# A macaron block with FFN, attention and HGRN2 mixer: conditioning columns formed from row sums, and two sets of transfers given other places

**Profiler page.** The page is one execution under the profiler, slowest core; times in us unless marked ns, Lnnn a source line. Parts: engine busy times, 40 slices in busy tenths (PEclk is TensorE's granted clock), DMA queues, the critical chain, the costliest instruction groups (busy, mean ns, idle before and its releaser), DMA issues.

```text
span 2510.9 us, 41806 instructions; the slowest of 8 cores (2491.7 to 2510.9 us)
## 1 busy us (share of the span) xinstructions
PE 2433.5 (97%) x13314; PEld 1162.1 (46%) x13314; DVE 1389.4 (55%) x2535; ACT 927.2 (37%) x1649; POOL 206.2 (8%) x292
## 2 busy tenths in 40 slices
PE   4998999999999999999999999999999999999998
PEld 2444444444444444444444444444444444444444
DVE  5752466544385386386386386386486476434243
ACT  2311411223344444444444445444444434222221
POOL 1001100000100100100100100100101001000000
PEclk9999999999999999999999999999999999999999
DMA  9999899869589789789699656666665755865663
GB/s 265 230 249 236 233 209 230 235 195 305 163 232 232 226 227 235 228 220 230 224 206 258 210 193 205 210 196 210 218 201 187 231 164 176 285 210 189 218 192 122
DMA packets 136306, 545.20 MB, mean 217 GB/s; under 512 B 16416, under 2 KB 18720, under 8 KB 123552
## 3 DMA queue, kind: packets, MB, share of 16 engines
q1 hardware_dynamic: 120688, 440.20, 55.0%
q0 software_dynamic: 6192, 43.00, 13.2%
q10 hardware_dynamic: 9216, 59.33, 7.7%
HBM read 516.78 MB, written 94.37 MB: 243 GB/s over the span
## 4 chain that ended last, share of the span: by engine, by line
PE 83%; DMA 13%; DVE 2%; issue 1%; SPq 1%; ACT 0%; DVEq 0%; POOL 0%; ACTq 0%; POOLq 0%
PE psum_all L558 21%; PE psum_all L574 20%; PE psum_all L598 20%; DMA fw<-wf_s 5%; PE psum_all L627 4%; PE psum_all L724 4%; PE psum_all L620 4%; DMA wf_s<-fw 4%; DMA fw<-w_ffn 3%; PE psum_all L636 2%; PE psum_all L504 1%; DMA stg<-w_cond 1%; PE psum_all L638 1%; DMA mw<-wm_s 1%; PE psum_all L612 1%
## 5 line engine op out<-in xcount | busy, mean ns | idle before, releaser
L598 PE MATMUL psum_all<-fw,act 128*128 128x512 bf16 x2288 | 539.8, 384 | 28.0 <-DMA fw<-wf_s 16.8
L558 PE MATMUL psum_all<-hF,fw 128*128 128x512 bf16 x2288 | 542.5, 380 | 3.6 <-DMA fw<-wf_s 2.2
L574 PE MATMUL psum_all<-hF,fw 128*128 128x512 bf16 x2288 | 541.0, 379 | 0.0
L906 ACT ACTIVATE tg<-psum_all 128x512 f32<-128x512 f32 x352 | 210.0, 597 | 699.4 <-PE psum_all L558 682.1
L1174 DVE SCALAR_TENSOR_TENSOR tg<-tg,psum_all 128x512 f32<-128x512 f32 x352 | 240.9, 684 | 281.6 <-ACT tg L906 278.9
L598 PEld LDWEIGHTS psum_all<-fw,act 128*128 128x128 bf16 x2288 | 220.4, 99 | 295.0 <-issue 55.3
L558 PEld LDWEIGHTS psum_all<-hF,fw 128*128 128x128 bf16 x2288 | 218.5, 98 | 258.8 <-issue 13.7
L574 PEld LDWEIGHTS psum_all<-hF,fw 128*128 128x128 bf16 x2288 | 218.0, 98 | 253.7 <-issue 6.9
L1180 DVE SCALAR_TENSOR_TENSOR act<-tg,psum_all 128x512 bf16<-128x512 f32 x352 | 241.0, 685 | 74.4 <-PE psum_all L574 68.2
L1191 DVE TENSOR_TENSOR ob<-psum_all,G 128x512 f32<-128x512 f32 x112 | 74.8, 686 | 143.9 <-ACT tg L913 143.2
L913 ACT ACTIVATE tg<-psum_all 128x512 f32<-128x512 f32 x128 | 75.9, 599 | 182.1 <-PE psum_all L598 165.3
(11 more groups left out here) (162 smaller groups left out, 2389.0 us busy)
## 6 DMA issues: line engine op xcount, KB each, us to landing
fw<-wf_s SPq DMA_DIRECT2D x320, 512.0 KB, 7.6
mw<-wm_s ACTq DMA_DIRECT2D x53, 1024.0 KB, 10.0
fwe<-wf_s SPq DMA_DIRECT2D x96, 512.0 KB, 4.5
stg<-w_cond SPq DMA_DIRECT2D x36, 1024.0 KB, 20.2
xre<-x SPq DMA_DIRECT2D x40, 512.0 KB, 15.5
wf_s<-w_ffn POOLq DMA_DIRECT2D x17, 1024.0 KB, 16.4
fw<-w_ffn POOLq DMA_DIRECT2D x32, 512.0 KB, 14.3
wf_s<-fw SPq DMA_DIRECT2D x32, 512.0 KB, 20.2
```

Of the source, the lines that this page charges most:

```text
L558: mt = P.matmul(bank(b), lhsT=w3[:, kk, 0:128], rhs=h[:, kk, :], start=(kk == 0), stop=(kk == 7))
L574: mt = P.matmul(bank(b + 1), lhsT=w3[:, kk, 128:256], rhs=h[:, kk, :], start=(kk == 0), stop=(kk == 7))
L598: mt = P.matmul(bank(tt), lhsT=acts[i][:, f, tt * 128:(tt + 1) * 128], rhs=wt[:, (f - f0) * 512:(f - f0 + 1) * 512], start=(f == 0), stop= ...
L906: A.activation(out=tg[(gi - 1) % 2][:], in_=bank(2 * (p % 2)), func=AF.Tanh, scale=0.5).then_inc(s_tanh, 1)
```

**Old kernel.**

| what | value |
|---|---|
| time, median of 3 runs (lowest, highest) | 2516.13 us (2511.61, 2576.36) |
| the profiled execution's own time | 2511.9 us |
| its span on the slowest core (all cores) | 2510.9 us (2491.7 to 2510.9) |
| TensorE (PE) busy | 2433.5 us, 97% of the span |
| VectorE (DVE) busy | 1389.4 us, 55% |
| ScalarE (ACT) busy | 927.2 us, 37% |
| granted TensorE clock, core 1, mean | 0.995 |
| PE idle before L598 (second products), all releasers | 28.0 us |
| of it for loads of second-product chunks from the copy / from w_ffn | 16.8 us / 6.1 us |
| one 128x1024 f32 VectorE operation out of PSUM (L1321) | 1225 ns |
| DMA engines' busy share, 125 to 188 us / 188 to 251 us | 1.02 / 0.95 |

**Reference program.**

```python
c_act = jax.nn.silu(c)
mod = (c_act @ w_cond[layer] + b_cond[layer])[:, None, :]      # (B, 1, 9 * 1024)
sh1, sc1, gt1, sh2, sc2, gt2, sh3, sc3, gt3 = jnp.split(mod, 9, axis=-1)
h = _rmsnorm(x, norm_pre[layer, 0]) * (1.0 + sc1) + sh1        # half-step FFN 1
y = _swiglu(h, ffn_w_in[layer, 0], ffn_w_out[layer, 0])        # 1024 -> 2 * 2816 -> 1024
x = x + 0.5 * gt1 * _rmsnorm(y, norm_post[layer, 0])
h = _rmsnorm(x, norm_pre[layer, 1]) * (1.0 + sc2) + sh2        # token mixer
y = _token_mixer(h, w_mix_in[layer], w_mix_out[layer], ...)
x = x + gt2 * _rmsnorm(y, norm_post[layer, 1])
h = _rmsnorm(x, norm_pre[layer, 2]) * (1.0 + sc3) + sh3        # half-step FFN 2
y = _swiglu(h, ffn_w_in[layer, 1], ffn_w_out[layer, 1])
x = x + 0.5 * gt3 * _rmsnorm(y, norm_post[layer, 2])
```

**Change tried.** Shift and scale of the mixer and of the second FFN (vectors 3, 4, 6, 7) are summed by the two row products of 512 columns that the gates used already; VectorE multiplies the 128x1024 rows by the identity and reduces each group of 128 to get the column layout. The steps at which pieces of w_cond are summed (and, with them, loaded) change for six vectors. The 17 casts of the second FFN's weights go to other steps: steps 0 to 21 are first products, 22 and above second products.

```diff
-        (4, [(0, "g", 16), (0, "g", 18), (0, "g", 20), (0, "o", 2)], (0, "o", 8), (0, "o", 9)),
-        (3, [(0, "o", 12), (0, "o", 14), (0, "o", 16), (0, "o", 18)], (0, "o", 20), (0, "o", 21)),
-        (5, [(1, "g", 4), (1, "g", 6), (1, "g", 8), (1, "g", 10)], (1, "g", 11), (1, "g", 12)),
-        (7, [(1, "g", 13), (1, "g", 15), (1, "g", 17), (1, "g", 19)], (1, "g", 20), (1, "g", 21)),
-        (6, [(1, "o", 0), (1, "o", 3), (1, "o", 6), (1, "o", 9)], (1, "o", 10), (1, "o", 11)),
-        (8, [(1, "o", 12), (1, "o", 15), (1, "o", 18), (1, "o", 21)], (1, "o", 22), (1, "o", 23))):
+        (4, [(0, "g", 13), (0, "g", 15), (0, "g", 17), (0, "g", 19)], (0, "g", 20), (0, "g", 21)),
+        (3, [(1, "g", 1), (1, "g", 3), (1, "g", 5), (1, "g", 7)], (1, "g", 8), (1, "g", 9)),
+        (5, [(1, "g", 10), (1, "g", 12), (1, "g", 14), (1, "g", 16)], (1, "g", 17), (1, "g", 18)),
+        (7, [(1, "g", 19), (1, "g", 21), (1, "o", 2), (1, "o", 5)], (1, "o", 8), (1, "o", 9)),
+        (6, [(1, "o", 10), (1, "o", 12), (1, "o", 14), (1, "o", 17)], (1, "o", 20), (1, "o", 21)),
+        (8, [(1, "o", 22), (2, "g", 0), (2, "g", 2), (2, "g", 4)], (2, "g", 6), (2, "g", 7))):
...
-CASTS = {3: (8, 14, 20, 26), 4: (2, 8, 14, 20, 26), 5: (2, 8, 14, 20), 6: (2, 6, 10, 14)}
+CASTS = {3: (6, 11, 16, 21), 4: (2, 7, 12, 17), 5: (2, 7, 12, 17), 6: (1, 4, 8, 12, 16)}
...
-                if v % 3 != 2:
+                if v == 1:
                     for c in range(8):
                         mt = P.matmul(bank(banks[0])[:, c:c + 1], lhsT=acc[:, c * 128:(c + 1) * 128], rhs=onesf[:, 0:1], start=True, stop=True)
                 else:
...
+                src = bank(banks[0])[:, 0:8]
+                if v % 3 != 2 and k:
+
+                    src = (sh_col if v % 3 == 0 else a_col)[:, k, :]
+                    rows = acc[:].rearrange("p (c e) -> p c e", e=128)
+                    V.tensor_tensor(out=rows, in0=bank(banks[0], 2).rearrange("p (c e) -> p c e", e=128),
+                                    in1=ident[:].unsqueeze(1).broadcast_to([128, 8, 128]), op=ALU.mult).then_inc(s_setup, 1)
+                    V.wait_ge(s_setup, colsum[0] + 1)
+                    V.tensor_reduce(out=src, in_=rows, axis=AX.X, op=ALU.add).then_inc(s_setup, 1)
+                    colsum[0] += 2
+                    V.wait_ge(s_setup, colsum[0])
...
-                    V.tensor_tensor(out=sh_col[:, k, :], in0=bank(banks[0])[:, 0:8], in1=bcol[:, v, :], op=ALU.add).then_inc(s_modc, 1)
+                    V.tensor_tensor(out=sh_col[:, k, :], in0=src, in1=bcol[:, v, :], op=ALU.add).then_inc(s_modc, 1)
...
-                if (j, c) == (6, 0):
-                    SP.wait_ge(d_wf1, 16 * 13)
-                if j == 6 and c >= 26 and c % 2 == 0:
-                    SP.wait_ge(d_wf2[(c - 26) // 2], 16)
+                if (j, c) == (6, 0):
+                    SP.wait_ge(d_wf1, 16 * 12)
+                if j == 6 and c >= 24 and c % 2 == 0:
+                    SP.wait_ge(d_wf2[(c - 24) // 2], 16)
```

More of the change, by code:

```diff
@@ L234, in build @@
         d_wf1 = sem("cast_wf1")
-        d_wf2 = [sem("cast_wf2_%d" % i) for i in range(4)]
+        d_wf2 = [sem("cast_wf2_%d" % i) for i in range(5)]
         d_wm = {g: sem("cast_wm" + g) for g in MG}
@@ L1146, in mod_fin @@
                 V.wait_ge(s_mod, n + 1)
+                src = bank(banks[0])[:, 0:8]
[8 more added lines that the diff above has]
+                    V.wait_ge(s_setup, colsum[0])
                 if v % 3 == 1:
                     V.wait_ge(d_cols, 32)
-                    V.scalar_tensor_tensor(out=a_col[:, k, :], in0=bank(banks[0])[:, 0:8], scalar=1.0, in1=bcol[:, v, :],
+                    V.scalar_tensor_tensor(out=a_col[:, k, :], in0=src, scalar=1.0, in1=bcol[:, v, :],
                                            op0=ALU.add, op1=ALU.add).then_inc(s_setup, 1)
@@ L1653, in cast_second @@
             def cast_second():
-                G_.dma_start(out=wf_s[1, 2 * n[0]:2 * n[0] + 2], in_=wf_d[1, 2 * n[0]:2 * n[0] + 2]).then_inc(d_wf1 if n[0] < 13 else d_wf2[n[0] - 13], 16)
+                G_.dma_start(out=wf_s[1, 2 * n[0]:2 * n[0] + 2], in_=wf_d[1, 2 * n[0]:2 * n[0] + 2]).then_inc(d_wf1 if n[0] < 12 else d_wf2[n[0] - 12], 16)
                 n[0] += 1
```

**Forecast.** TensorE was taken to bound the kernel, busy 2433.5 of 2510.9 us. Credits of 3 and 7 us, 10 in all, less 1 us for VectorE, left 9 us: 2506 us, range 2494 to 2518 us.

**Effect.** The edit cost 0.81% of the run time.

The changed kernel is slower. Over 16 runs of each its median is 2532.53 us against 2512.57 us, and the ratio to the kernel before is 1.0081 (95% interval 1.0063 to 1.0098), about 20 us.

A forecast was written before the change was run, and what follows sets the result against it.

The forecast's parts named there:

- The row sums are nearly free on TensorE: New way of summing on TensorE: a column sum held it 1.84 us, a row sum 1.88 us, so four change nothing.
- The price put on VectorE: Two passes over 128x1024 for each of four vectors: 2.4 us a vector, absorbed at 55% busy, charged 1 us.
- 3 us from fewer w_cond loads in job 0's second products: Job 0's second products lose the w_cond loads: 3 of their 6.1 us wait for w_ffn chunks credited.
- 7 us from casts that keep out of the second products: Next mixer blocks and second products: 7 of 8.8 us of waits following casts credited, casts ending at step 17 in jobs 4, 5.
- will turn up elsewhere, in job 1 or behind the cast that stays at step 21 of job 3: Same bytes move, so part of the waiting reappears in job 1 or behind job 3's step 21 cast; no size given.
- The way to the other side: Closer casts and earlier w_cond loads, DMA engines at 1.02, delay more chunks than spared: about 10 us more waiting, 2524 us.

**Why the prediction was wrong.**

The prediction was 2506 us, 9 us faster than its starting point; the kernel became about 20 us slower (ratio 1.0081, 1.0063 to 1.0098). **The main cause is the new places of the second FFN's casts in jobs 3 and 6, behind which DMA issues of ScalarE and SyncE are held up, on the slowest cores until TensorE waits.** On core 7, the slowest in the profile, TensorE waits 10.9 us for an activation that ScalarE's held issue delays, which it did not do before, and 6.1 us more for chunks of first products. With only the 17 casts put back the ratio is 0.9975 (0.9938 to 1.0012); with the new places in jobs 3 and 6 alone it is 1.0063 (1.0027 to 1.0098); with the old places in those two jobs and the new ones in the other two (and one cast left at step 26 of job 4) it is 0.9999 (0.9965 to 1.0032).

- **The row sums are nearly free on TensorE: right.** The seven row sums of the changed kernel keep it busy for 13.2 us, 1.9 us each, where a column sum before took 1.84 us. The price put on VectorE, 2.4 us a vector, was right too. The changed kernel's groups on core 7 (busy, mean ns):

```profile
L520 PE MATMUL psum_all<-acc,onesf 128*128 128x512 f32 x28 | 13.2, 592 | 0.0
...
L1152 DVE TENSOR_TENSOR acc<-psum_all,ident 128x1024 f32<-128x1024 f32 x4 | 4.9, 1221 | 9.6 <-PE psum_all L520 9.6
L1155 DVE TENSOR_REDUCE a_col<-acc 128x8 f32<-128x1024 f32 x2 | 2.4, 1220 | 0.2
L1155 DVE TENSOR_REDUCE sh_col<-acc 128x8 f32<-128x1024 f32 x2 | 2.4, 1220 | 0.2
```

  One product and one reduction are 1221 + 1220 ns = 2.4 us, four times 9.8 us, and no TensorE wait is put down to them.
- **3 us from fewer w_cond loads in job 0's second products: wrong.** Their wait for w_ffn chunks was 5.3 us on core 7 before and 7.1 us after. In the mean of the eight cores it was 5.4 us before, 5.7 us in the changed kernel, and 4.5 us with the same pieces and the old casts, which come only after job 0: no gain that stands out from one execution to another.
- **7 us from casts that keep out of the second products, with no price on where the casts go: the step that failed.** The prediction read waits that followed a cast, called them the cast's price and credited their removal. The removal itself came about: between 640 and 1450 us the waits of second products and mixer for their chunks fell by 7.3 us in the mean of the eight cores, though by 4.3 us on core 7. What failed is the other side of the term. Of the new steps the prediction said only that part of the waiting "will turn up elsewhere, in job 1 or behind the cast that stays at step 21 of job 3", and put no figure on it; it never asked which DMA issues would stand behind each cast. Two kinds did. The casts of step 16 in jobs 3 and 6 went out some 4 us ahead of ScalarE's load of the mixer's K weights, whose issue then took 7.83 and 8.04 us on core 7 and stopped ScalarE's activations; the attention's scores product waited 10.9 us for them. And the first casts of these jobs were 18 and 14 us apart, and a gate product twice got its chunk over 5 us late. In the mean of the eight cores the waits of scores and gate products grew by 9.4 us, but very unevenly: cores 1 and 3, on which they did not grow, became 20.6 and 9.9 us faster than before, while cores 0, 2, 4 and 7 have 14 to 18 us more of them, and the time is that of the slowest core. That issues are held behind casts could be read before the change: SyncE's took 8.24 us at 724.84 us and 9.65 us at 914.55 us on core 7, behind casts at 721.17 and 911.74 us.
- **The way to the other side was half right.** It gave 2524 us by chunks that the closer casts and the earlier w_cond loads delay, in a stretch of full DMA engines. In jobs 3 and 6 chunks were late behind closer casts, though that the spacing alone does it was not shown; the w_cond loads cost nothing measurable, and the loss lies between 690 and 1400 us, not in the stretch at 125 to 188 us where the engines were read as full; and half of the long waits came through an engine that it did not name, ScalarE, held by its own DMA issue.
- **A moved cast moves the wait.** With the two casts of step 16 at 17 the scores waits were gone and one chunk wait of up to 13.4 us came behind step 21, ratio 1.0100 (1.0056 to 1.0145). With the K load issued later, casts unmoved, the scores waits were gone too, which shows that they came through ScalarE's issue, but the ratio was still 1.0062 (1.0012 to 1.0112), with a chunk wait of 8.7 us on one core. With the casts 24 to 27 us apart, but the last two of jobs 4 and 5 only 14 us, chunk waits behind those two were 14.3 and 13.0 us on one core and the ratio 1.0076 (1.0044 to 1.0108).

A long wait also costs the clock for a few microseconds. The changed kernel on core 7, windows of 5 us across the scores wait of job 6 (length, PE busy, granted clock, DMA share, GB/s):

```profile
1350.00:1355.00 5.00, 3.95 (x23) 1.00 0.89 119
1355.00:1360.00 5.00, 0.50 (x4) 0.83 0.58 137
1360.00:1365.00 5.00, 5.00 (x15) 0.50 0.99 309
1365.00:1370.00 5.00, 5.00 (x38) 0.99 1.02 343
```

After some 5 us without work TensorE ran 5 us at 0.50, its 1.2 GHz level: about 2.5 us more lost. Eight products of one gate step took 3.60 us there (from 1360.47 us on) and 1.89 us in the next window.

What stays open: what it is that holds the issues, a queue's room or the DMA engines' own order, was not tried, and that the late chunks of the gate product come from SyncE's held issues is read from the traces alone. Shown is that they are held behind a cast, and that on core 7 two issuers were let go at the same moment in job 3 (780.3 us) and 0.8 us apart in job 6. A cast just ahead does not suffice: on cores 1 and 3 the K load of job 6 came 3.6 us behind a cast and was issued in 0.33 us. Nor is a short spacing a price by itself: the kernel before had two casts 14 us apart in job 6 (1286.18 and 1300.20 us, core 7) and no wait over 3.6 us there. And why in the changed kernel one core of nearly each pair of neighbours is over 15 us slower than the other, in 50 of 52 pairs against 5 of 96 in the kernel before, was not asked.

**What to carry to other kernels.**

Before a large transfer is moved, list the DMA issues of every engine in the 10 to 15 us behind its new place (here issues were held until 11.5 and 12.5 us after the cast), compute engines that issue their own loads first; a held issue there can stop that engine's compute. A wait that a trace puts behind one cast is only half of the sum: price the new place as well, from other places in the trace where a like transfer stands just ahead of an issue. Where several late transfers stand in a row, removing one wait may only let the kernel run into the next, so an experiment is read by its waits as well as by its time. And where the time is that of the slowest of several cores, read every core: here the gain came on some and the loss on others.

**What the runs showed of the hardware that was not expected.**

A DMA issue was no fixed small cost here. In the changed kernel the 53 mixer loads from ScalarE took 0.326 to 0.333 us to issue, while the K load, 0.326 us in the median, took 8.04 us behind a cast (core 7; min, median and max in ns):

```profile
L1049 ACTq DMA_DIRECT2D mw<-wm_s x53: 326/326/333, 647.2 to 2093.7; - x53
L1049 ACTq DMA_DIRECT2D mk<-wm_s x7: 326/326/8037, 772.5 to 1910.7; - x7
```

SyncE's single issues of over 4 us are, on this core from 640 us on, all before 1400 us, where the last cast goes out at 1346 us; after that the longest is 2.14 us. The Trainium skill, "DMA: Bandwidth & Descriptors", section "Issuing engines are not separate DMA queues", says that all issuers share the same 16 DMA engines and that the sequencer's time to initiate a DMA "is usually small relative to the DMA itself". The trace agrees in the usual case, 0.33 us against a median of 7.7 us to landing for ScalarE's loads; behind a cast the issue alone took 8.04 us, and there the measurement decides.
